# Constant loads at the start of a hybrid decoder layer: sixteen loads on GpSimd against three packed ones on SyncE

## The chip, the cores and the metric

One Trainium2 chip, all eight of its NeuronCores, one launch. The cores run the same program on their own share of the data and exchange nothing. The metric is device time in microseconds (us) of the slowest core, from the start to the end of the execution. Engines are named PE (TensorE), ACT (ScalarE), DVE (VectorE), POOL (GpSimd) and SP (SyncE, which here only issues transfers).

## What is computed

One layer of a decoder, for a prompt of 2048 tokens and for 8 sample tokens with 4096 cached positions each. Model width is 1024.

```python
hp = rms_norm(yp, norm_g[l])
rq, rk, rv, rg, dq, dk, dv, dg = project(hp, w_in[l], pos_p, ...)   # one 1024 x 4096 projection, rotary on q and k
o_ret, S_p = retention_prompt(rq, rk, rv)                            # 4 heads, per-head decay, chunks of 128
o_diff = diff_prompt(dq, dk, dv, lam)                                # 4 heads, two softmax maps each, causal
yp = merge(yp, o_ret, o_diff, rg, dg, ...)                           # per-head norm, silu gate, output projection, residual
```

The sample tokens go through the same projection; their attention runs over gathered cache pages. `lam` is `exp(sum(lambda_q1*lambda_k1)) - exp(sum(lambda_q2*lambda_k2)) + 0.2`. Outputs are the two y, the new keys and values, and the retention states.

## The kernel before

Each core computes keys and values of all 16 prompt tiles (128 rows each) but queries, gates and outputs only of its own 256 rows (two tiles, `TILE_A` and `TILE_B`) and of one sample row (`TILE_S`). The projection is cut into ten column groups of 512, and the work into units (group, tile), about 80 in all, walked in one written-out order by every engine with a loop `for s in range(SLOTS)`. Unit 0 and unit 1 are the group `G_DQ` for tiles A and B, unit 2 is `G_DQ` for the sample row, and units 3 and on are the group `G_D0` for tile 0, tile 1 and so on. Each engine's instruction order is the order of the code, with semaphores between the engines; nothing is reordered by a scheduler.

For each unit, ACT rounds the turned rows of x (`x_raw`) to a high part (`x_hi`), DVE makes the low part (`x_lo`), and PE multiplies three products (hi*hi, hi*lo, lo*hi) for each of eight chunks of 128 into a PSUM bank. There are two banks, `z_bank[u % 2]`. The weights of a group come in four pairs of chunks (`load_w(pair)`, 512 KB each, pairs 0 to 3 for `G_DQ` and 4 to 7 for `G_D0`), and ACT and DVE split them in the same way (`split_w`). A row norm needs the plain rows too (`load_rows(u)`): ACT squares them (`square_rows`), POOL takes the inverse root in eleven small instructions (`row_norms`, through `rsqrt_steps`), and only then ACT may empty a bank, in `keep_d`, whose wait is the one for the inverse roots:

```python
act.wait_ge(z_ready, u + 1)
act.wait_ge(rstd_ready, rstd_batch(u) + 1)
```

ACT's order at slot `s` is: round the first half of the x of the next unit but one (`split_x(NEXT_X[s], 0)`), empty the bank of unit `s - 1` (`keep_d`), split weights, round the second half of x, square rows. At slot 1 it rounds the x of unit 3, called x3 in what follows, then empties the bank of unit 0, then splits weight pairs 4 and 5; at slot 2 it empties unit 1 and splits pairs 6 and 7.

SP issues all large transfers in one queue, in the order of its code. Those ahead of its loop are the two small vectors `norm_g` and `xs`, weights 0, x0, weights 1 to 3, x1, the plain rows of units 0 and 1 (here rows 0 and rows 1), weights 4 and 5, x3, weights 6 and 7. x3 goes to the buffer of x0 and its issue waits for `x_low` to be 2. POOL issues sixteen small constant loads in its own queue right at the start; they all count on the semaphore `consts_in`, for which DVE waits in `setup()` and POOL in the first `head_norms`. Four of them bring the `lambda` vectors and four the norm gains, each broadcast to 128 partitions from a vector in memory.

Of the kernel before, what the change touches and what calls it, by code (L numbers as in the profile page):

```python
# [24 lines left out]
I32 = mybir.dt.int32  # L25
ACT = mybir.ActivationFunctionType
# [15 lines left out]
STEP = P // CORES  # L42
# [13 lines left out]
NROW = NT + 3  # L56
# [123 lines left out]
LOADS = NPAGE // 2  # L180
ROW_BATCHES = [[0, 1], [2], [3, 4], [5]]
T_PER_PAIR, S_PER_PAIR = 6, 12
CONSTS = 16

LATE = 12
KEYS_AT = [FIRST[G_D0] + 3 + (NT - 3) * x // LATE for x in range(LATE)] + [FIRST[G_R0] + 3 + 2 * x for x in range(LOADS - LATE)]
# [79 lines left out]
def shape_constants(core):  # L266

    f = np.float32
    idx = np.arange(P)
    rows = [np.arange(t * P, (t + 1) * P) for t in range(NT)]  # L270
    rows += [CORES * (idx + P * i) + core for i in range(2)] + [np.full(P, PAST)]

    def rope(p, theta, n):
        freqs = f(theta) ** (-np.arange(0, n, 2, dtype=f) / f(n))
        ang = p.astype(f)[:, None] * freqs[None, :]
        return np.concatenate([np.cos(ang), np.sin(ang)], axis=1).astype(f)

# [12 lines left out]
    return {  # L290
        "c_ident": np.eye(P, dtype=f),
        "c_causal": np.where(wide[None, :] <= CORES * idx[:, None] + core, 0.0, MASKED).astype(f),
        "c_ret_mask": (idx[:, None] <= CORES * np.arange(STEP)[None, :] + core).astype(f),
        "c_rope_ret": np.stack(rope_ret),
        "c_rope_diff": np.concatenate([rope(r, 500000.0, 2 * HALF_ROT) for r in rows], axis=1),
        "c_dec_k": np.concatenate(dec_k, axis=1).astype(f),
        "c_dec_q": np.concatenate(dec_q, axis=1).astype(f),
        "c_own": np.concatenate([own_head, own_map], axis=1).astype(f),
        "c_lane": (idx % (P // 2)).astype(np.int32)[:, None],
    }  # L300


def program(nc, io):
# [3 lines left out]
    psum = lambda n, w=512: ctx.enter_context(nc.psum_tensor(f"ps_{n}", [P, w], F32))  # L307


    ident = sb("ident", [P, P])  # L310
    ident_r = sb("ident_r", [P, P], F32R)
    ident_bf = sb("ident_bf", [P, P], BF16)
    ones = sb("ones", [P, P])
    causal = sb("causal", [P, A_UNIT], BF16)
    ret_mask = sb("ret_mask", [P, STEP])
    rope_diff = sb("rope_diff", [P, NROW, 2, HALF_ROT])
    dec_k = sb("dec_k", [P, NT + 1, NH])
    dec_q = sb("dec_q", [P, 3, NH])
    own = sb("own", [P, NH + HC])
    own_head, own_map = own[:, 0:NH], own[:, NH:]  # L320
    norm_g = sb("norm_g_cols", [P, DC])
    xs = sb("xs", [P, DC])
    xs_g = sb("xs_g", [P, DC])
    u_cols = xs
    row_sum = [sb(f"row_sum{i}", [P, 512]) for i in range(2)]
    gqk = sb("gqk", [P, 2, DH])
    gout = sb("gout", [P, 2, P])
    neg_lam = sb("neg_lam", [P, 1])
    lam_s = sb("lam_s", [P, 2])
    pages = sb("pages", [P, LOADS], I32)  # L330
    lane = sb("lane", [P, 1], I32)
# [264 lines left out]
    def _(sp):  # L596
# [71 lines left out]
        for pair in range(1, 4):  # L668
            load_w(pair)
        load_x(1)  # L670
        load_rows(0)
        load_rows(1)
        for pair in range(4, 6):
            load_w(pair)
        load_x(3)
        for pair in range(6, 8):
            load_w(pair)
        tables = 0
        for s in range(-1, SLOTS):
            if s >= 0:  # L680
# [46 lines left out]
    def _(act):  # L727
# [311 lines left out]
    def _(pool):  # L1039
# [48 lines left out]
        def head_norms(b):  # L1088
            us = BATCHES[b]
            n = len(us) * maps_of(b)  # L1090
            if b == 0:
                pool.wait_ge(consts_in, 16 * CONSTS)
                link(pool.tensor_scalar(gqk[:, 0, :], gqk[:, 0, :], -QSCALE, None, ALU.mult))
            pool.wait_ge(ssq_ready, D_INDEX[us[-1]] + 1)
            rows = ROWS_WITH.get(b, [])
            m = n + len(rows)
            y = q_norms[b] if b < 2 else nt_y[:, 0:m]
            if rows:
                pool.wait_ge(nat_squared, nat_index(FIRST[G_D0] + rows[-1]) + 1)
# [65 lines left out]

        link(pool.memset(ones[:], 1.0))
        pool.sem_inc(ones_ready, 1)
        for dst, name in ((ident[:], "c_ident"), (ret_mask[:], "c_ret_mask"),
                          (rope_diff[:].rearrange("p r a f -> p (r a f)"), "c_rope_diff"),
                          (dec_k[:].rearrange("p r h -> p (r h)"), "c_dec_k"), (dec_q[:].rearrange("p r h -> p (r h)"), "c_dec_q"),  # L1170
                          (own[:], "c_own"), (lane[:], "c_lane"), (pages[:], "pages")):
            pool.dma_start(dst, io[name]).then_inc(consts_in, 16)
        for i, name in enumerate(("lambda_q1", "lambda_k1", "lambda_q2", "lambda_k2")):
            pool.dma_start(lam_in[:, i, :], io[name].to_broadcast([P, DH])).then_inc(consts_in, 16)
        for i, name in enumerate(("q_norm_g", "k_norm_g")):
            pool.dma_start(gqk[:, i, :], io[name].to_broadcast([P, DH])).then_inc(consts_in, 16)
        for i, name in enumerate(("ret_out_g", "diff_out_g")):
            pool.dma_start(gout[:, i, :], io[name].to_broadcast([P, P])).then_inc(consts_in, 16)
        for us in ROW_BATCHES[:1]:
            row_norms(us)  # L1180
        gathers = 0
# [43 lines left out]
    def _(dve):  # L1225
# [46 lines left out]
                row_product(g, c)  # L1272

        def setup():
            dve.wait_ge(consts_in, 16 * CONSTS)
            step(dve.tensor_copy(ident_r[:], ident[:]))
            step(dve.tensor_copy(ident_bf[:], ident[:]))
            step(dve.tensor_scalar(gout[:, 1, :], gout[:, 1, :], 1.0 - LAM_INIT, None, ALU.mult))
            link(dve.tensor_tensor(lam_in[:, 0::2, :], lam_in[:, 0::2, :], lam_in[:, 1::2, :], ALU.mult))
            link(dve.tensor_scalar(pages[:], pages[:], float(P // 2), None, ALU.mult))  # L1280
            link(dve.tensor_tensor(pages[:], pages[:], bc(lane[:], [P, LOADS]), ALU.add))
            dve.sem_inc(index_ready, 1)
            dve.sem_inc(setup_done, 1)
            dve.tensor_reduce(lam_s[:], lam_in[:, 0::2, :], AX, ALU.add).then_inc(lam_sum, 1)
# [636 lines left out]
def laid_out(inputs):  # L1921
# [17 lines left out]
        "cache_k": a["cache_k"].reshape(N_PHYS * P, 512),  # L1939
        "cache_v": a["cache_v"].reshape(N_PHYS * P, 512),  # L1940
    }
    shared.update({n: a[n].reshape(1, -1) for n in PARAMS})
    prompt = a["x_prompt"][0]
    maps = []
    for core in range(CORES):
        own = prompt[core::CORES]
        rows = np.concatenate([prompt, own, np.repeat(a["x_sample"][core], P, axis=0)]).reshape(NROW, P, D)
        tiled = rows[:NT + 2].reshape(NT + 2, P, DC, P)
        turned = tiled.transpose(0, 3, 2, 1).reshape(NT + 2, P, D)
        pages = np.repeat(a["page_table"][core].reshape(LOADS, 2).T, P // 2, axis=0)  # L1950
# [28 lines left out]
```

## Time and profile before

| what | value |
|---|---|
| median of 3 executions | 710.28 us (708.38 to 711.94) |
| the profiled execution's own time | 709.58 us |
| its span, slowest core (core 6) | 707.8 us |
| spans of cores 0 to 7 | 705.7, 700.6, 697.5, 705.1, 705.1, 707.4, 707.8, 702.5 us |
| PE, DVE, ACT, POOL busy on core 6 | 86%, 63%, 48%, 44% of the span |

The span is the time from the first to the last instruction on a core. The profiled execution's own time is 1.8 us longer than its longest span. In the timeline rows a line gives start, duration, engine and line, the operation with what it writes and reads, and in brackets how long the engine stood idle just before it and whom it waited for.

### The profile page before, as it was taken

The page shows a single profiled execution, that of the slowest core. Times are in us where ns is not written, and L with a number is a line of the kernel's source. Part 1 is how long each engine was busy: PE and PEld are TensorE (multiplying, and loading weights), DVE is VectorE, ACT ScalarE, POOL GpSimd, SP SyncE. Part 2 cuts the span into 40 slices and gives each one's busy share as a digit, 9 for nine tenths or more (in the row PEclk, how much of TensorE's full clock was granted, in tenths as well). Part 3 has the DMA queues.
Part 4 walks back from the last instruction along what each step waited for, and adds up shares of the span by engine and source line. Part 5 has one row for each costly group of instructions (what it writes and reads, how often), then busy time and mean ns, then how long its engine had stood idle before and what let it go on. Part 6 is the DMA issues. An engine that isn't in the chain of part 4 may idle for free.

```text
span 707.8 us, 9127 instructions; the slowest of 8 cores (697.5 to 707.8 us)
## 1 busy us (share of the span) xinstructions
PE 608.6 (86%) x2873; PEld 472.4 (67%) x2881; DVE 449.4 (63%) x793; ACT 338.5 (48%) x748; POOL 314.2 (44%) x636
## 2 busy tenths in 40 slices
PE   3575879887688999999999999987999899977595
PEld 2454657665556786778877777765778678855483
DVE  3584556688865676686555553365456658588777
ACT  3374347665653533443544445553353334467450
POOL 5267867878843011001237887784000100243314
PEclk9888989999989999999999999999999999989998
DMA  8953596862614342514255756623225111741330
GB/s 165 288 169 126 197 276 199 269 235 78 220 39 152 96 127 72 157 35 158 68 166 163 241 175 206 216 88 90 86 97 162 47 57 63 233 147 50 121 125 30
DMA packets 41196, 100.68 MB, mean 142 GB/s; under 512 B 4502, under 2 KB 18554, under 8 KB 41148
## 3 DMA queue, kind: packets, MB, share of 16 engines
q1 hardware_dynamic: 35884, 82.67, 37.4%
q0 software_dynamic: 5136, 17.39, 8.5%
q8 instruction: 23, 0.38, 0.2%
q14 instruction: 25, 0.20, 0.1%
q10 hardware_dynamic: 128, 0.03, 0.0%
HBM read 90.34 MB, written 9.74 MB: 141 GB/s over the span
## 4 chain that ended last, share of the span: by engine, by line
PE 21%; POOL 14%; DVE 7%; issue 5%; ACT 3%; POOLq 0%; DVEq 0%; ACTq 0%
PE ps_z L1652 4%; PE ps_z L1654 4%; PE ps_z L1653 4%; POOL sb_dk_buf L1110 2%; PE ps_score L1715 2%; DVE sb_row_sum L1255 1%; ACT sb_p_all L940 1%; POOL sb_dk_buf L1109 1%; PE ps_os L1753 1%; POOL sb_sk L1072 1%; PE ps_score L1695 1%; POOL sb_p_all L1072 1%; PE ps_inner L1739 1%; PE ps_score L1706 1%; PE ps_score L1696 1%
## 5 line engine op out<-in xcount | busy, mean ns | idle before, releaser
L1652 PE MATMUL ps_z<-sb_w_hi,sb_x_hi 128*128 128x512 f32 x576 | 249.7, 433 | 29.1 <-DVE sb_x_lo L1233 16.7
L1653 PE MATMUL ps_z<-sb_w_lo,sb_x_hi 128*128 128x512 f32 x576 | 232.3, 403 | 0.0
L1654 PE MATMUL ps_z<-sb_w_hi,sb_x_lo 128*128 128x512 f32 x576 | 232.2, 403 | 0.0
L1233 DVE TENSOR_TENSOR sb_x_lo<-sb_x_raw,sb_x_hi 128x512 fp32r<-128x512 f32 x144 | 107.7, 750 | 101.0 <-ACT sb_x_hi L737 99.3
L1652 PEld LDWEIGHTS ps_z<-sb_w_hi,sb_x_hi 128*128 128x128 f32 x576 | 112.9, 196 | 66.5 <-issue 15.0
L1654 PEld LDWEIGHTS ps_z<-sb_w_hi,sb_x_lo 128*128 128x128 f32 x576 | 112.5, 195 | 26.0
L737 ACT CAST sb_x_hi<-sb_x_raw 128x512 fp32r<-128x512 f32 x144 | 89.1, 620 | 80.8 <-PE ps_z L1654 56.0
L1653 PEld LDWEIGHTS ps_z<-sb_w_lo,sb_x_hi 128*128 128x128 f32 x576 | 113.1, 196 | 19.1
L1137 POOL TENSOR_TENSOR sb_sk<-sb_sk,sb_turned_part 128x128 f32<-128x128 f32 x20 | 10.6, 530 | 130.4 <-DVE sb_turned_part L1324 130.3
L1137 POOL TENSOR_TENSOR sb_sk<-sb_sk,sb_z_sq 128x128 f32<-128x128 f32 x20 | 11.3, 563 | 124.8 <-DVE sb_z_sq L1324 124.4
L864 ACT ACTIVATE sb_p_all<-ps_score,sb_block_stats 128x1024 f32<-128x1024 f32 x24 | 26.8, 1116 | 72.5 <-DVE sb_block_stats L1342 72.5
L1322 DVE TENSOR_TENSOR sb_sk<-sb_kz,sb_table 128x256 f32<-128x256 f32 x40 | 17.2, 430 | 35.1 <-ACT sb_kz L820 32.8
L1342 DVE TENSOR_REDUCE sb_block_stats<-ps_score 128x1 f32<-128x1024 f32 x24 | 29.4, 1224 | 15.4 <-PE ps_score L1698 10.0
L1297 DVE TENSOR_REDUCE sb_ssq<-sb_z_sq 128x4 f32<-128x256 f32 (+1 forms) x37 | 16.3, 439 | 30.3 <-ACT sb_z_sq L794 22.5
L899 ACT COPY sb_kT_r<-ps_turn 128x256 f32<-128x256 f32 x34 | 12.6, 372 | 38.1 <-PE ps_turn L1726 38.1
L886 ACT COPY sb_aT<-ps_score 128x1024 f32<-128x1024 f32 x12 | 12.2, 1015 | 38.8 <-PE ps_score L1706 38.8
L1695 PE MATMUL ps_score<-sb_kT,sb_qT 128*128 128x512 f32 x48 | 24.0, 501 | 6.4 <-DVE sb_o_all L1396 4.3
L846 ACT CAST sb_kT<-ps_inner 128x512 fp32r<-128x512 f32 x32 | 18.9, 592 | 21.0 <-PE ps_inner L1672 20.9
L1753 PE MATMUL ps_os<-sb_sk,sb_v_r 128*128 128x272 f32 (+15 forms) x128 | 23.9, 309 | 3.3 <-DVE sb_sk L1410 3.3
L1672 PE MATMUL ps_inner<-sb_ident_r,sb_split_parts 128*128 128x128 f32 x80 | 10.9, 263 | 18.2 <-DVE sb_split_parts L1333 14.2
L1739 PEld LDWEIGHTS ps_inner<-sb_qT_r,sb_kT_r 128*128 128x128 f32 x128 | 21.1, 198 | 7.4 <-ACT sb_kT_r L899 5.1
L1739 PE MATMUL ps_inner<-sb_qT_r,sb_kT_r 128*128 128x256 f32 (+15 forms) x128 | 23.8, 308 | 2.5 <-ACT sb_kT_r L899 2.5
(313 smaller groups left out, 1131.9 us busy)
## 6 DMA issues: line engine op xcount, KB each, us to landing
sb_x_raw<-x_turned SPq DMA_DIRECT2D x72, 512.0 KB, 4.2
sb_p_all<-x_rows SPq DMA_DIRECT2D x18, 512.0 KB, 5.7
sb_w_raw<-w_all SPq DMA_DIRECT2D x14, 512.0 KB, 6.2
sb_v_d<-w_all SPq DMA_DIRECT2D x12, 512.0 KB, 7.5
sb_p_all<-w_all SPq DMA_DIRECT2D x10, 512.0 KB, 6.8
out_k<-sb_dk_buf SPq DMA_DIRECT2D x16, 256.0 KB
out_v<-sb_v_d SPq DMA_DIRECT2D x8, 512.0 KB
sb_table<-c_rope_ret SPq DMA_DIRECT2D x37, 64.0 KB, 3.8
```

The costliest lines, as they stand in the source:

```text
L737: act.copy(x_hi[n % X_RING][:], x_raw[x % 2][:, 4 * half:4 * half + 4, :]).then_inc(x_high, 1)
L846: act.copy(kT[:, :, t * P:(t + 1) * P], src).then_inc(d_kept, 1)
L864: act.activation(p_all[:, m, u, :], score_bank[:], ACT.Exp, bias=unit_min[:, m, u:u + 1], scale=-1.0, accum_out=sums[:, m, u:u + 1]).then_ ...
L1137: pool.tensor_tensor(y[:, :, 0, :], y[:, :, 0, :], turned[j % 2][:, :, 0, :], ALU.subtract)
L1233: dve.tensor_tensor(x_lo[n % X_RING][:], x_raw[x % 2][:, 4 * half:4 * half + 4, :], x_hi[n % X_RING][:], ALU.subtract).then_inc(x_low, 1)
L1342: dve.tensor_reduce(unit_min[:, m, u:u + 1], score_bank[:], AX, ALU.min).then_inc(min_ready, 1)
L1652: pe.matmul(z[:], hi(c), w_hi[w % W_RING][:], start=(c == 0), stop=False)
L1653: pe.matmul(z[:], hi(c), w_lo[w % W_RING][:], start=False, stop=False)
L1654: last = pe.matmul(z[:], lo(c), w_hi[w % W_RING][:], start=False, stop=(c == DC - 1))
L1695: pe.matmul(dst, qT[:, head, 2 * m, own], keys, start=True, stop=False)
L1739: last = pe.matmul(inner_bank[:, at:(h + 1) * OWN], kT_r[j % 2][:, h, :], qT_r[:, 2 * pair + h, STEP * t:OWN], start=True, stop=True)
L1753: last = pe.matmul(os_bank[h][:, STEP * t:OWN + KEPT], v_r[(j - 6) % 3][:, h * P:(h + 1) * P], sk[j % SK_RING][:, h, STEP * t:OWN + KEPT], ...
```

## The change

The tiles `ident`, `ret_mask`, `rope_diff`, `dec_k`, `dec_q`, `own`, `gqk` and `gout` become slices of one tile `packed` (128 x 924 floats), which the host lays out, the four gains already repeated over the partitions. The page indices and the lane number become one tile `page_lane` (128 x 17), and the four lambda vectors one load of 128 x 256. These three loads move from POOL's queue to SP's, where they stand behind rows 1 and ahead of weights 6. In SP's queue weights 4 and 5 also move ahead of rows 0 and rows 1, and x3 moves behind weights 6 and 7. ACT gets an exponential on a 128 x 2 piece of `ones` as its first instruction.

```diff
-CONSTS = 16
+
+PACKED = [("ident", P), ("ret_mask", STEP), ("rope_diff", NROW * 2 * HALF_ROT), ("dec_k", (NT + 1) * NH), ("dec_q", 3 * NH),
+          ("own", NH + HC), ("q_norm_g", DH), ("k_norm_g", DH), ("ret_out_g", P), ("diff_out_g", P)]
...
-    ident = sb("ident", [P, P])
+    packed = sb("packed", [P, PACKED_WIDTH])
+    part = lambda n, w: packed[:, PACKED_AT[n]:PACKED_AT[n] + w]
+    ident = part("ident", P)
...
-    pages = sb("pages", [P, LOADS], I32)
-    lane = sb("lane", [P, 1], I32)
+    page_lane = sb("page_lane", [P, LOADS + 1], I32)
+    pages, lane = page_lane[:, 0:LOADS], page_lane[:, LOADS:LOADS + 1]
...
         load_x(1)
+        for pair in range(4, 6):
+            load_w(pair)
         load_rows(0)
         load_rows(1)
-        for pair in range(4, 6):
+        sp.dma_start(packed[:], io["c_packed"]).then_inc(consts_in, 16)
+        sp.dma_start(page_lane[:], io["page_lane"]).then_inc(consts_in, 16)
+        sp.dma_start(lam_in, io["lambdas"].rearrange("p (i d) -> p i d", d=DH)).then_inc(consts_in, 16)
+        for pair in range(6, 8):
             load_w(pair)
         load_x(3)
-        for pair in range(6, 8):
-            load_w(pair)
...
+        act.wait_ge(ones_ready, 1)
+        act.activation(lam_s[:], ones[:, 0:2], ACT.Exp)
         act.wait_ge(first_in, 32)
         split_w(0)
...
-                pool.wait_ge(consts_in, 16 * CONSTS)
+                pool.wait_ge(consts_in, 48)
...
-        for dst, name in ((ident[:], "c_ident"), (ret_mask[:], "c_ret_mask"),
-                          (rope_diff[:].rearrange("p r a f -> p (r a f)"), "c_rope_diff"),
-                          (dec_k[:].rearrange("p r h -> p (r h)"), "c_dec_k"), (dec_q[:].rearrange("p r h -> p (r h)"), "c_dec_q"),
-                          (own[:], "c_own"), (lane[:], "c_lane"), (pages[:], "pages")):
-            pool.dma_start(dst, io[name]).then_inc(consts_in, 16)
-        for i, name in enumerate(("lambda_q1", "lambda_k1", "lambda_q2", "lambda_k2")):
-            pool.dma_start(lam_in[:, i, :], io[name].to_broadcast([P, DH])).then_inc(consts_in, 16)
-        for i, name in enumerate(("q_norm_g", "k_norm_g")):
-            pool.dma_start(gqk[:, i, :], io[name].to_broadcast([P, DH])).then_inc(consts_in, 16)
-        for i, name in enumerate(("ret_out_g", "diff_out_g")):
-            pool.dma_start(gout[:, i, :], io[name].to_broadcast([P, P])).then_inc(consts_in, 16)
...
-            dve.wait_ge(consts_in, 16 * CONSTS)
+            dve.wait_ge(consts_in, 48)
```

On SP, from the first weights on, the kernel before has these rows. `sb_x_raw0` is the buffer of x0 and later of x3, `sb_p_all<-x_rows` are rows 0 and 1, and of the `sb_v_d` rows the first is weights 4 and 5, the second weights 6 and 7.

```order
L629 DMA sb_w_raw0<-w_all 128x1024
L601 DMA sb_x_raw0<-x_turned 128x1024
L629 DMA sb_w_raw1<-w_all 128x1024
L629 DMA sb_o_all<-w_all 128x1024 x2
L601 DMA sb_x_raw1<-x_turned 128x1024
L608 DMA sb_p_all<-x_rows 128x1024 x2
L629 DMA sb_v_d<-w_all 128x1024 x2
L601 DMA sb_x_raw0<-x_turned 128x1024
L629 DMA sb_v_d<-w_all 128x1024 x2
```

In the changed kernel the same place has these.

```order
L639 DMA sb_w_raw0<-w_all 128x1024
L611 DMA sb_x_raw0<-x_turned 128x1024
L639 DMA sb_w_raw1<-w_all 128x1024
L639 DMA sb_o_all<-w_all 128x1024 x2
L611 DMA sb_x_raw1<-x_turned 128x1024
L639 DMA sb_v_d<-w_all 128x1024 x2
L618 DMA sb_p_all<-x_rows 128x1024 x2
L685 DMA sb_packed<-c_packed 128x924
L686 DMA sb_page_lane<-page_lane 128x17
L687 DMA sb_scores<-lambdas 128x256
L639 DMA sb_v_d<-w_all 128x1024 x2
L611 DMA sb_x_raw0<-x_turned 128x1024
```

Rows 1 was the eighth large (512 KB) transfer of the queue and is now the tenth; x3 was the eleventh and is the thirteenth, with the three constant loads ahead of it too.

On ACT, the first rows of the kernel before and then of the changed kernel, up to the first x:

```order
L748 ACT_TABLE_LOAD
L748 ACTIVATE sb_w_hi<-sb_w_raw,sb_norm_g_cols 128x512
L737 CAST sb_x_hi<-sb_x_raw 128x512 x2
L748 ACTIVATE sb_w_hi<-sb_w_raw,sb_norm_g_cols 128x512 x3
L748 ACTIVATE sb_w_hi<-sb_o_all,sb_norm_g_cols 128x512 x4
```

```order
L980 ACT_TABLE_LOAD
L980 ACTIVATE sb_lam_s<-sb_ones 128x2
L761 ACTIVATE sb_w_hi<-sb_w_raw,sb_norm_g_cols 128x512
L750 CAST sb_x_hi<-sb_x_raw 128x512 x2
L761 ACTIVATE sb_w_hi<-sb_w_raw,sb_norm_g_cols 128x512 x3
L761 ACTIVATE sb_w_hi<-sb_o_all,sb_norm_g_cols 128x512 x4
```

The table load now hangs on the new exponential and no longer on the first weight split, and it is still the only one in the program.

## Rows read from the trace of the kernel before

**Rows 1.** The page, core 6: the span, and busy time of each engine.
```profile
span 707.8 us, 9127 instructions; the slowest of 8 cores (697.5 to 707.8 us)
PE 608.6 (86%) x2873; PEld 472.4 (67%) x2881; DVE 449.4 (63%) x793; ACT 338.5 (48%) x748; POOL 314.2 (44%) x636
```

**Rows 2.** Timeline of ACT at the start, core 6.
```profile
7.61 1.28 ACT L748 ACT_TABLE_LOAD   x1 [7.61 <-DMA sb_w_raw<-w_all]
...
12.76 1.33 ACT L748 ACTIVATE sb_w_hi<-sb_w_raw,sb_norm_g_cols 128x512 fp32r<-128x512 f32 x2 [1.27 <-DMA sb_w_raw<-w_all]
...
21.42 1.33 ACT L748 ACTIVATE sb_w_hi<-sb_o_all,sb_norm_g_cols 128x512 fp32r<-128x512 f32 x2 [5.78 <-DMA sb_o_all<-w_all]
25.36 0.62 ACT L737 CAST sb_x_hi<-sb_x_raw 128x512 fp32r<-128x512 f32 x1 [2.61 <-DMA sb_x_raw<-x_turned]
...
28.13 1.06 ACT L758 ACTIVATE sb_p_all<-sb_p_all 128x1024 f32<-128x1024 f32 x1 [0.39 <-DMA sb_p_all<-x_rows]
...
33.12 0.62 ACT L737 CAST sb_x_hi<-sb_x_raw 128x512 fp32r<-128x512 f32 x1 [3.84 <-DMA sb_x_raw<-x_turned]
34.97 0.69 ACT L789 ACTIVATE sb_aT<-ps_z,sb_rstd 128x512 f32<-128x512 f32 x1 [1.23 <-POOLq L1086]
```

**Rows 3.** Spans of four cores, with the mean granted clock.
```profile
core 2: 697.5 us, clock 0.955
...
core 5: 707.4 us, clock 0.939
core 6: 707.8 us, clock 0.954
core 7: 702.5 us, clock 0.959
```

**Rows 4.** Timeline of ACT: emptying unit 0, cores 2, 7 and 5.
```profile
30.81 0.69 ACT L789 ACTIVATE sb_aT<-ps_z,sb_rstd 128x512 f32<-128x512 f32 x1 [2.02 <-POOLq L1086]
```
```profile
33.04 0.69 ACT L789 ACTIVATE sb_aT<-ps_z,sb_rstd 128x512 f32<-128x512 f32 x1 [0.20 <-POOLq L1086]
```
```profile
37.86 0.69 ACT L789 ACTIVATE sb_aT<-ps_z,sb_rstd 128x512 f32<-128x512 f32 x1 [2.56 <-POOLq L1086]
```

**Rows 5.** Core 6 by stretch: engines' busy time, granted clock, DMA share, GB/s.
```profile
0.00:6.00 6.00, 0.59 (x2) 0.50 (x2) 0.41 (x3) 0.00 (x0) 4.76 (x13) 1.00 0.42 78
6.00:12.00 6.00, 0.88 (x2) 0.78 (x3) 2.35 (x4) 3.77 (x5) 4.39 (x9) 1.00 1.06 288
12.00:20.00 8.00, 6.01 (x17) 3.77 (x16) 3.16 (x5) 2.67 (x4) 0.00 (x0) 1.00 0.92 131
20.00:36.00 16.00, 10.02 (x30) 7.20 (x30) 9.12 (x13) 6.48 (x12) 5.27 (x16) 0.79 0.97 309
0.00:28.10 28.10, 11.61 (x29) 7.88 (x30) 9.31 (x17) 10.12 (x16) 9.15 (x21) 0.91 0.86 198
0.00:33.10 33.10, 16.61 (x47) 11.87 (x48) 13.68 (x23) 11.27 (x18) 12.21 (x30) 0.90 0.88 218
```

**Rows 6.** Core 6, first 40 us: queues (packets, MB, share of 16 engines); slowest constant load.
```profile
q1 hardware_dynamic: 2589, 8.39, 66.0%
q0 software_dynamic: 528, 0.61, 18.6%
...
sb_gout<-diff_out_g POOLq DMA_DIRECT2D x1, 64.0 KB, 14.7
```

**Rows 7.** Timeline, core 6: POOL's first and last constant load, SP's x3, DVE's setup.
```profile
1.63 0.77 POOL L1172 DMA_DIRECT2D sb_ident<-c_ident  x1 [0.69 <-POOL sb_ones L1166]
...
9.79 0.60 POOL L1178 DMA_DIRECT2D sb_gout<-diff_out_g  x1
...
11.70 0.33 SPq L601 DMA_DIRECT2D sb_x_raw<-x_turned  x1
12.07 4.73 SPq L629 DMA_DIRECT2D sb_v_d<-w_all  x2
...
46.61 0.22 DVE L1276 CAST sb_ident_r<-sb_ident 128x128 fp32r<-128x128 f32 x1
```

**Rows 8.** The same view, 20 to 36 us, cores 4 and 5.
```profile
20.00:36.00 16.00, 9.07 (x30) 7.02 (x30) 9.04 (x13) 5.68 (x11) 4.89 (x13) 0.79 0.97 340
...
20.00:36.00 16.00, 7.92 (x25) 6.02 (x26) 7.67 (x12) 5.35 (x10) 3.20 (x8) 0.68 0.88 268
```

More of the change, by code:

```diff
@@ L182 @@
 T_PER_PAIR, S_PER_PAIR = 6, 12
-CONSTS = 16
+PACKED = [("ident", P), ("ret_mask", STEP), ("rope_diff", NROW * 2 * HALF_ROT), ("dec_k", (NT + 1) * NH), ("dec_q", 3 * NH),
+          ("own", NH + HC), ("q_norm_g", DH), ("k_norm_g", DH), ("ret_out_g", P), ("diff_out_g", P)]
+PACKED_AT = {n: sum(w for _, w in PACKED[:i]) for i, (n, _) in enumerate(PACKED)}
+PACKED_WIDTH = sum(w for _, w in PACKED)
 LATE = 12
@@ L289, in shape_constants @@
     wide = np.arange(A_UNIT)
+    own = np.concatenate([own_head, own_map], axis=1)
+    packed = {
+        "ident": np.eye(P, dtype=f),
+        "ret_mask": (idx[:, None] <= CORES * np.arange(STEP)[None, :] + core).astype(f),
+        "rope_diff": np.concatenate([rope(r, 500000.0, 2 * HALF_ROT) for r in rows], axis=1),
+        "dec_k": np.concatenate(dec_k, axis=1).astype(f),
+        "dec_q": np.concatenate(dec_q, axis=1).astype(f),
+        "own": own,
+    }
     return {
-        "c_ident": np.eye(P, dtype=f),
+        "c_packed": np.concatenate([packed[n] for n, w in PACKED[:len(packed)]], axis=1),
         "c_causal": np.where(wide[None, :] <= CORES * idx[:, None] + core, 0.0, MASKED).astype(f),
-        "c_ret_mask": (idx[:, None] <= CORES * np.arange(STEP)[None, :] + core).astype(f),
         "c_rope_ret": np.stack(rope_ret),
[L295 to L299, printed above, removed]
     }
@@ L314, in program @@
     causal = sb("causal", [P, A_UNIT], BF16)
[L315 to L319, printed above, removed]
+    ret_mask = part("ret_mask", STEP)
+    rope_diff = part("rope_diff", NROW * 2 * HALF_ROT).rearrange("p (r a f) -> p r a f", r=NROW, a=2)
+    dec_k = part("dec_k", (NT + 1) * NH).rearrange("p (r h) -> p r h", h=NH)
+    dec_q = part("dec_q", 3 * NH).rearrange("p (r h) -> p r h", h=NH)
+    own = part("own", NH + HC)
     own_head, own_map = own[:, 0:NH], own[:, NH:]
@@ L325, in program @@
     row_sum = [sb(f"row_sum{i}", [P, 512]) for i in range(2)]
-    gqk = sb("gqk", [P, 2, DH])
-    gout = sb("gout", [P, 2, P])
+    gqk = part("q_norm_g", 2 * DH).rearrange("p (i d) -> p i d", i=2)
+    gout = part("ret_out_g", 2 * P).rearrange("p (i e) -> p i e", i=2)
     neg_lam = sb("neg_lam", [P, 1])
     lam_s = sb("lam_s", [P, 2])
-    pages = sb("pages", [P, LOADS], I32)
-    lane = sb("lane", [P, 1], I32)
+    page_lane = sb("page_lane", [P, LOADS + 1], I32)
+    pages, lane = page_lane[:, 0:LOADS], page_lane[:, LOADS:LOADS + 1]
     w_raw = [sb(f"w_raw{i}", [P, 2, 512]) for i in range(2)]
@@ L1941, in laid_out @@
     }
-    shared.update({n: a[n].reshape(1, -1) for n in PARAMS})
+    params, lambdas = (np.concatenate([np.repeat(a[n].reshape(1, -1), P, axis=0) for n in x], axis=1) for x in (PARAMS[4:], PARAMS[:4]))
+    shared["lambdas"] = lambdas
     prompt = a["x_prompt"][0]
@@ L1950, in laid_out @@
         pages = np.repeat(a["page_table"][core].reshape(LOADS, 2).T, P // 2, axis=0)
-        maps.append({**shared, **shape_constants(core), "w_all": w_all(core), "x_rows": rows,
-                     "x_turned": np.ascontiguousarray(turned), "pages": np.ascontiguousarray(pages),
-                     "xs_cols": np.ascontiguousarray(a["x_sample"][core, 0].reshape(DC, P).T),
+        lane = (np.arange(P) % (P // 2)).astype(np.int32)[:, None]
+        shapes = shape_constants(core)
+        packed = np.ascontiguousarray(np.concatenate([shapes.pop("c_packed"), params], axis=1))
+        maps.append({**shared, **shapes, "c_packed": packed, "page_lane": np.ascontiguousarray(np.concatenate([pages, lane], axis=1)), "w_all": w_all(core), "x_rows": rows,
+                     "x_turned": np.ascontiguousarray(turned), "xs_cols": np.ascontiguousarray(a["x_sample"][core, 0].reshape(DC, P).T),
                      "state": np.ascontiguousarray(a["state_ret"][0, core][:, retention_order(core)])})
```

## The prediction

> **What bounds the kernel now.** I began with the page: PE is busy for 86% of the span, and no other engine comes near that [rows 1]. A change that touches only loads and one ScalarE instruction in the first 40 us can move the end in one way only: by moving the point from which the steady work starts. So I asked two things: what starts that work, and whether a shift there is still there at the end.
>
> For the first I read ACT's timeline at the start [rows 2]. ACT stands still until weights 0 land (7.61), again for weights 1 (12.76), for weights 3 (21.42, after 5.78 us of idling), for x1 (25.36), a little for rows 1 (28.13), for x3 (33.12, after 3.84 us), and last for POOL's inverse roots (34.97). Every one of these but the last is a landing of SP's queue, and the last is a fixed chain behind such a landing: from rows 1 landed (28.13) to unit 0's bank being emptied (34.97) it is 6.84 us. From 34.97 on ACT works through bank 0, weights 4 and 5, bank 1, weights 6 and 7 and two squares. I call the start of that row, L789, the gate.
>
> For the second I compared cores, which run the same program and differ in how fast their transfers came. Core 2 passes the gate at 30.81 and ends at 697.5; core 7 at 33.04 and 702.5; core 6 at 34.97 and 707.8; core 5 at 37.86 and 707.4 [rows 3, 4]. Core 5 against core 2 is 7.05 us later at the gate and 9.9 us later at the end; core 5 against core 7 is 4.82 and 4.9. So a microsecond at the gate is worth 1.0 to 1.4 at the end. I take 1.15, near the lower end, because core 6 ends later than core 5 though it starts earlier: part of the spread has another cause.
>
> **Why the landings are late.** The stretches show it [rows 5]: 288 GB/s from 6 to 12 us, then 131 GB/s from 12 to 20 us with the DMA engines 92% busy, then 309 GB/s. The engines are busy and move little. What is in flight besides SP's queue is POOL's: 0.61 MB took 18.6% of 40 us, that is 7.4 us of all 16 engines, while 8.39 MB in SP's queue took 66.0%, 26.4 us, or 318 GB/s of its own time [rows 6]. The constants' last load, issued at 9.79, took 14.7 us to land, so it was in the air until 24.5 [rows 6, 7]; the weak stretch lies inside.
>
> **The change part by part.**
>
> *Constants off POOL.* Sixteen issues from 1.63 to 10.39 go [rows 7]; POOL's next work is the inverse roots after 28 us, so this alone is worth nothing. What counts is the 7.4 us of DMA time. In SP's queue the same 0.61 MB costs 2.0 us at 309 GB/s. That leaves 5.4 us.
>
> *Order of the queue.* Rows 1 moves from eighth to tenth large transfer, and x3 from eleventh to thirteenth. A large transfer is 0.524 MB, 1.7 us at 309 GB/s, so both are pushed back 3.4 us, and x3 by the constants' 2.0 us as well.
>
> I work out both landings from bytes. By 6 us the core has moved 78 x 6 = 0.47 MB [rows 5]. I keep that and let 309 GB/s run from there. A landing comes after its bytes are through: at 28.1 the core had moved 198 x 28.1 = 5.56 MB, while everything up to rows 1 and the constants is 8 x 0.524 + 0.61 = 4.80 MB, so 0.76 MB or 2.4 us lie between; at 33.1 it is 218 x 33.1 = 7.22 against 11 x 0.524 + 0.61 = 6.38, so 2.7 us [rows 2, 5]. (Queue mates that run ahead on the quicker DMA engines are in this; I keep it.)
>
> Rows 1 after: ten large transfers are 5.24 MB; (5.24 - 0.47) / 0.309 = 15.4 us, so 6 + 15.4 + 2.4 = 23.8. Plus 6.84 gives 30.7 for POOL's part of the gate. x3 after: 13 x 0.524 + 0.61 = 7.43 MB; 6.96 / 0.309 = 22.5, so 6 + 22.5 + 2.7 = 31.2; rounding its first half takes 0.62 [rows 2], so 31.9 (all rounded to a tenth of a us). The gate opens with the later one: 31.9 against 34.97, 3.1 us earlier, and x3 now sets it, no longer POOL's chain.
>
> *Early table load.* The load takes 1.28 us at 7.61, between weights 0 landing and their split [rows 2]. Moved to the first microseconds it is hidden by the wait for weights 0. But ACT idles 1.27 us for weights 1 right after, at 12.76, so the time saved there turns into a longer wait for weights 1. I cost it at nothing; if weights 1 came 2 us sooner the 1.28 us would be real for unit 0, and still nothing for the gate, which waits for x3. The Trainium skill, in "ScalarE: Activation LUTs", section "What ACT_TABLE_LOAD costs", puts a switch at about 2.66 us with the drain; the row has 1.28 and the next instruction at once. By either figure the sum is the same.
>
> *Later need of the constants.* They stand between rows 1 and weights 6, so they land before x3, about 27 us by the same sum; DVE first needs them in its setup at 46.61 [rows 7]. 19 us of cover; nothing. POOL's own wait comes later still.
>
> *SP's issues.* Before, SP was held for 4.73 us over weights 6 and 7, evidently with a full queue [rows 7]; now three more loads stand ahead of them. What is queued behind is x3, rows for units 3 and 4, and the next x. A full queue means that the DMA engines do not lack work, so I cost it at nothing. Weights 6 and 7 move ahead of x3 and are needed 5 us after the gate. x3's issue waits for DVE's low parts of x0, met at 11.70, long before its new turn.
>
> *PE.* It finishes units 0 and 1 sooner and then idles longer. In 20 to 36 us its granted clock is 0.79 [rows 5]; a longer idle stretch makes that lower, but here PE waits for the gate and the loss is hidden.
>
> **Sum.** 3.1 us at the gate, times 1.15, is 3.6 us: 709.58 - 3.6 = 706.0 against the profiled execution's own time, whose span of 707.8 becomes 704.2. That execution lies 0.7 below the median of the three runs, well inside their scatter of 3.6 us; I keep 706.0, which is 0.6% under the median of 710.28. The bounds come from the rate: at 268 GB/s (core 5) x3 lands at 6 + 26.0 + 2.7 = 34.7 and the gate opens at 35.3, 0.3 later than now; at 340 (core 4) it is 6 + 20.5 + 2.7 + 0.6 = 29.8, 5.2 earlier [rows 8].
>
> **The rivals.**
>
> *More is gained.* Nothing but large plain transfers runs at the higher rate. At 340 GB/s the gain is 5.2 x 1.15 = 6.0 us: 703.6. For it: core 4 had this rate over 16 us. Against it: core 5, with the same program, had 268 in that time. Chance 0.2. The Trainium skill, in "DMA: Bandwidth & Descriptors", section "Bandwidth", gives about 358 GB/s for each core when both cores of a memory stack are busy. By that figure x3 would land at about 28.2 and the time would be near 702.5, an estimate; no stretch in these rows reaches it.
>
> *Slower: the weak stretch stays, and x3 is last in the queue.* The constants may only have been in the air during a dip that the eight cores' reading causes. Then 12 to 20 us still moves 131 GB/s: by 20 us 0.47 + 1.73 + 1.05 = 3.25 MB, the other 4.18 MB take 13.5 us at 309, x3 lands at 36.2, the gate opens at 36.8, 1.9 us later than now, and the time is 711.7. It decides from a mean rate after 6 us below 271 GB/s (6.96 MB in 34.4 - 2.7 - 6 = 25.7 us). For it: x3 does get 3.4 us of weights ahead of it. Against it: the engines were 92% busy in the dip, and POOL's 7.4 us fit the missing (309 - 131) x 8 / 309 = 4.6 us plus the 2.0 us that the bytes deserve. Chance 0.12.
>
> *The start is gained and given back.* Later waits, for gathers or for POOL, could absorb it: 709.6. The cores speak against it [rows 3, 4]. Chance 0.13.
>
> **How the numbers follow.** The forecast, x3 at about 31 us and 704 to 708, has 0.5; more gained 0.2; given back 0.13; slower 0.12; 0.05 is left for what I don't see. The range 702.5 to 710.0 takes in the forecast, no change and most of the larger gain, and leaves out the slower case and the far end of the page's figure. A difference of 0.5% (3.5 us) is about what this measurement can tell, and the forecast lies just past it: faster takes three quarters of the forecast's chance and nearly all of the larger gain, 0.56; same 0.36; slower 0.08.
>
> **What would show it.** Right: 12 to 20 us at about 300 GB/s; weights 3 split before 16 us; rows 1 squared near 24 and x3 rounded near 31 us, with L789's counterpart right behind it and no wait for POOL; the slowest core ending near 704. Wrong: the dip still there; x3 after 34 us; or a gate near 31 with spans that don't follow.

## The result and the profile after

Over 20 executions of each, the changed kernel takes 709.17 us (median) and the kernel before 711.67 us. The ratio is 0.9963, 95% interval 0.9945 to 0.998: faster by 0.37%, 2.6 us, with 1.4 to 3.9 us in the interval. That is less than the 0.5% which I took for the least step that can be measured, though with this many executions the interval does not reach 1. Executions in which one die was slowed are left out of every ratio here, and where hardly any others were left no ratio is given.

The profiled execution took 706.14 us, 3.0 below the median of its own 20. Its spans on three of the cores answer to [rows 3]; its slowest core is core 0:

```profile
core 0: 704.4 us, clock 0.948
...
core 2: 703.0 us, clock 0.953
core 3: 697.7 us, clock 0.958
```

ACT's timeline at the start of the changed kernel, core 0, answers to [rows 2]; lines have moved, L761 is the weight split, L750 the rounding of x, L771 the squares, L802 the emptying of a bank:

```profile
0.74 1.28 ACT L980 ACT_TABLE_LOAD   x1 [0.74 <-PEq L1970]
...
13.74 1.34 ACT L761 ACTIVATE sb_w_hi<-sb_o_all,sb_norm_g_cols 128x512 fp32r<-128x512 f32 x2 [0.52 <-DMA sb_o_all<-w_all]
16.11 0.62 ACT L750 CAST sb_x_hi<-sb_x_raw 128x512 fp32r<-128x512 f32 x1 [1.02 <-DMA sb_x_raw<-x_turned]
...
22.55 1.06 ACT L771 ACTIVATE sb_p_all<-sb_p_all 128x1024 f32<-128x1024 f32 x1
...
30.70 0.62 ACT L750 CAST sb_x_hi<-sb_x_raw 128x512 fp32r<-128x512 f32 x1 [6.99 <-DMA sb_x_raw<-x_turned]
31.23 0.68 ACT L802 ACTIVATE sb_aT<-ps_z,sb_rstd 128x512 f32<-128x512 f32 x1
```

Weights 3 are split at 13.74 (21.42 before), x1 is rounded at 16.11 (25.36), rows 1 squared at 22.55 (28.13). Then ACT stands idle for 6.99 us, waiting for x3 alone, and empties the bank with no wait for POOL. On the average of the eight cores x3 is rounded at 30.9 us where it was 32.3, far less of a gain than weights 3, x1 and rows 1 show.

The stretches of the same core answer to [rows 5]:

```profile
0.00:6.00 6.00, 0.59 (x2) 0.50 (x2) 0.41 (x3) 1.65 (x3) 0.39 (x5) 1.00 0.50 130
...
12.00:20.00 8.00, 7.74 (x30) 6.01 (x30) 6.59 (x11) 3.77 (x7) 0.00 (x0) 1.00 0.97 290
20.00:36.00 16.00, 5.33 (x17) 2.86 (x15) 8.12 (x13) 7.61 (x14) 5.25 (x24) 0.74 0.75 259
```

The dip from 12 to 20 us (131 GB/s on core 6, 99 to 244 over the eight cores) is gone: 290 GB/s here, and 278 to 309 over the eight cores by the same view. The last row is low because the queue runs dry: DMA share 0.75, and nothing moves on this core from 36 to 40 us.

Averaged over the eight cores, the gate opened at 34.4 us before (30.8 to 37.9) and at 31.4 after (29.6 to 32.8). A mark further on is where DVE scales the queries of units 0 and 1. DVE's timeline has it at 55.56 in the kernel before, core 6, and at 51.81 in the changed kernel, core 0:

```profile
55.56 1.23 DVE L1305 TENSOR_TENSOR sb_aT<-sb_aT,sb_block_stats 128x1024 f32<-128x1024 f32 x1 [1.71 <-POOLq L1106]
```

```profile
51.81 1.23 DVE L1309 TENSOR_TENSOR sb_aT<-sb_aT,sb_block_stats 128x1024 f32<-128x1024 f32 x1 [1.71 <-POOLq L1121]
```

Averaged over the eight cores it is at 52.0, and it was at 55.0 before: the 3.0 us are still there.

### The profile page after: what moved, and what is told of

The parts are those of the page before. It is cut to its first block and busy times, and to the rows that moved or that the text cites. A ratio compares the mean times of both kernels' runs of the same rounds, so it can differ in the third digit from the quotient of the medians.

```text
span 704.4 us, 9123 instructions; the slowest of 8 cores (697.7 to 704.4 us)
## 1 busy us (share of the span) xinstructions
PE 609.9 (87%) x2881; PEld 475.1 (67%) x2881; DVE 448.1 (64%) x793; ACT 338.3 (48%) x749; POOL 300.7 (43%) x620
## 5 line engine op out<-in xcount | busy, mean ns | idle before, releaser
L1237 DVE TENSOR_TENSOR sb_x_lo<-sb_x_raw,sb_x_hi 128x512 fp32r<-128x512 f32 x144 | 105.9, 738 | 104.9 <-ACT sb_x_hi L750 103.3
L750 ACT CAST sb_x_hi<-sb_x_raw 128x512 fp32r<-128x512 f32 x144 | 89.1, 620 | 82.3 <-PE ps_z L1658 58.3
L1152 POOL TENSOR_TENSOR sb_sk<-sb_sk,sb_turned_part 128x128 f32<-128x128 f32 x20 | 10.6, 530 | 129.6 <-DVE sb_turned_part L1328 129.4
L1346 DVE TENSOR_REDUCE sb_block_stats<-ps_score 128x1 f32<-128x1024 f32 x24 | 29.4, 1224 | 15.8 <-PE ps_score L1702 10.4
L1676 PEld LDWEIGHTS ps_inner<-sb_ident_r,sb_split_parts 128*128 128x128 f32 x80 | 8.6, 145 | 27.2 <-DVE sb_split_parts L1337 21.3
L1640 PE MATMUL ps_z<-sb_row_sum,sb_ones 128*128 128x512 f32 x20 | 14.1, 806 | 14.5 <-ACT sb_z_sq L807 9.3
```

Source lines behind the costliest of these rows:

```text
L750: act.copy(x_hi[n % X_RING][:], x_raw[x % 2][:, 4 * half:4 * half + 4, :]).then_inc(x_high, 1)
L1152: pool.tensor_tensor(y[:, :, 0, :], y[:, :, 0, :], turned[j % 2][:, :, 0, :], ALU.subtract)
L1237: dve.tensor_tensor(x_lo[n % X_RING][:], x_raw[x % 2][:, 4 * half:4 * half + 4, :], x_hi[n % X_RING][:], ALU.subtract).then_inc(x_low, 1)
L1346: dve.tensor_reduce(unit_min[:, m, u:u + 1], score_bank[:], AX, ALU.min).then_inc(min_ready, 1)
L1676: last = pe.transpose(inner_bank[:, i * P:(i + 1) * P].bitcast(F32R), src, ident_r[:])
```

## The experiments

All times are ratios to the kernel before, measured beside it on the same chip. Two marks are read in the trace of one execution of each kernel and averaged over eight cores: the gate and that second mark. Theories: A, the end moves one for one with the start; B, later waits absorb it; C, the broadcast reads make the dip; D, sixteen loads on GpSimd make it, whatever they read.

**Packed loads, old order.** The changed kernel with this queue:

```diff
         load_x(1)
-        for pair in range(4, 6):
-            load_w(pair)
         load_rows(0)
         load_rows(1)
+        for pair in range(4, 6):
+            load_w(pair)
+        load_x(3)
+        for pair in range(6, 8):
+            load_w(pair)
         sp.dma_start(packed[:], io["c_packed"]).then_inc(consts_in, 16)
         sp.dma_start(page_lane[:], io["page_lane"]).then_inc(consts_in, 16)
         sp.dma_start(lam_in, io["lambdas"].rearrange("p (i d) -> p i d", d=DH)).then_inc(consts_in, 16)
-        for pair in range(6, 8):
-            load_w(pair)
-        load_x(3)
```

> The three packed loads and the early exponential as in the changed kernel, but the queue keeps the order of before (rows 0 and 1, weights 4 and 5, x3, weights 6 and 7) and the packed loads come last. Bytes at 0.30 MB per us: rows 1 lands at 20.8 and x3 at 26.4, so the gate (emptying unit 0) opens at 27 to 28 us, about 4 us before the changed kernel's 31.4 (mean of its cores). Theory A, the end moves with the gate, 0.85 us for each: ratio to the kernel before about 0.991. Theory B, later waits absorb a start shift beyond the first few us: ratio about 0.996, as the changed kernel.

Gate 26.2, second mark 46.9, ratio 0.9882 (0.9849 to 0.9915), 8.4 us faster. The gate came 1 to 2 us sooner than I expected, and each us of it was worth 1.0 and not 0.85. For the time of the slowest core that is theory A, and B falls (the average core gains less, below). The changed kernel's own queue order, with the packed loads ahead of x3, costs it about 5.8 us of what the packed loads give.

ACT's timeline of this kernel, core 4, shows x3 and POOL's roots now ending close together:

```profile
19.22 1.06 ACT L771 ACTIVATE sb_p_all<-sb_p_all 128x1024 f32<-128x1024 f32 x1 [1.34 <-DMA sb_p_all<-x_rows]
...
24.16 0.62 ACT L750 CAST sb_x_hi<-sb_x_raw 128x512 fp32r<-128x512 f32 x1 [3.79 <-DMA sb_x_raw<-x_turned]
25.70 0.69 ACT L802 ACTIVATE sb_aT<-ps_z,sb_rstd 128x512 f32<-128x512 f32 x1 [0.92 <-POOLq L1101]
```

**Order only.** The kernel before, sixteen loads on GpSimd, with the changed order:

```diff
         load_x(1)
+        for pair in range(4, 6):
+            load_w(pair)
         load_rows(0)
         load_rows(1)
-        for pair in range(4, 6):
-            load_w(pair)
-        load_x(3)
         for pair in range(6, 8):
             load_w(pair)
+        load_x(3)
```

> The kernel before with only SP's order changed: weights 4 and 5 ahead of rows 0 and 1, x3 last; sixteen constants still on GpSimd. x3 is pushed back by two transfers, 3.4 us; mean gate 34.4 before, now about 36. Theory A: 1.3 to 2 us slower, ratio 1.002 to 1.003. Theory B: no difference, 1.000. The dip in GB/s from 12 to 20 us stays in both.

Gate 37.3, second mark 57.9, ratio 1.0023 (1.0004 to 1.0042), 1.6 us slower. The sign is A's, and the size is what I expected of it, though the gate moved more in this one profile (2.9 us) than the time did (0.3 to 3.0 us in the interval). Its dip is still there, 128 to 190 GB/s from 12 to 20 us on all cores.

**x3 early.** Packed loads, queue x1, rows 0, rows 1, x3, weights 4 to 7, packed loads:

```diff
         load_x(1)
-        for pair in range(4, 6):
-            load_w(pair)
         load_rows(0)
         load_rows(1)
+        load_x(3)
+        for pair in range(4, 6):
+            load_w(pair)
+        for pair in range(6, 8):
+            load_w(pair)
         sp.dma_start(packed[:], io["c_packed"]).then_inc(consts_in, 16)
...
-        for pair in range(6, 8):
-            load_w(pair)
-        load_x(3)
```

> The changed kernel with the queue order x1, rows 0, rows 1, x3, weights 4 to 7, packed loads last. x3 lands at about 23, rows 1 at 21, so POOL's inverse roots set the gate, at 26 to 27.5 us, 4 to 5 us before the changed kernel. Theory A: ratio 0.990 to 0.992. Theory B: 0.996. If weights 4 to 7 come too late for ACT behind the gate, it ends like the first kernel of this set.

Gate 26.3, second mark 46.9, ratio 0.9895 (0.9863 to 0.9926), 7.5 us faster. x3 was rounded 3.6 us sooner than in the first experiment, on the average of the cores, and bought nothing, because POOL's roots now set the gate (core 4):

```profile
21.03 0.62 ACT L750 CAST sb_x_hi<-sb_x_raw 128x512 fp32r<-128x512 f32 x1 [0.70 <-DMA sb_x_raw<-x_turned]
25.95 0.69 ACT L802 ACTIVATE sb_aT<-ps_z,sb_rstd 128x512 f32<-128x512 f32 x1 [4.30 <-POOLq L1101]
```

**No early exponential.** The changed kernel without it:

```diff
-        act.wait_ge(ones_ready, 1)
-        act.activation(lam_s[:], ones[:, 0:2], ACT.Exp)
```

> The changed kernel without the exponential at ACT's start; the table load returns to the first weight split. Weights 0 are split 1.3 us later, the gate waits for x3 and stays at 31 us: same time as the changed kernel, ratio 0.996 to the kernel before, by theory A and B alike. If the early table load carried the gain, 0.998 or more.

Gate 32.0, ratio 0.9951 (0.9931 to 0.997), not to be told from the changed kernel's 0.9963. The early load carries nothing.

**Four kernels read by their first 36 us only.** No ratio came out of this set: the vectors repeated in memory, the sixteen loads last on SyncE, the packed loads on GpSimd, and the early exponential alone. Three of the four are timed further down, and there their gates are within about half a us of those read here. The packed loads on GpSimd have no time at all.

The first is the kernel before, with the vectors laid out as 128 rows by the host:

```diff
-            pool.dma_start(lam_in[:, i, :], io[name].to_broadcast([P, DH])).then_inc(consts_in, 16)
+            pool.dma_start(lam_in[:, i, :], io[name]).then_inc(consts_in, 16)
...
-    shared.update({n: a[n].reshape(1, -1) for n in PARAMS})
+    shared.update({n: np.ascontiguousarray(np.repeat(a[n].reshape(1, -1), P, axis=0)) for n in PARAMS})
```

> The kernel before, but the eight lambda and gain vectors are already repeated over 128 partitions in memory, so the loads are plain: still sixteen, still on GpSimd, still beside the first weights, queue order of before. Theory C, the broadcast reads of one address make the dip: the 12 to 20 us stretch rises to about 290 GB/s, the gate opens at 28 us or so (0.6 MB beside the weights costs 2 us), ratio to before about 0.991. Theory D, sixteen small loads on GpSimd's queue are dear whatever they read: dip and gate as before, 34 us, ratio 1.000.

The dip is gone: 293 to 357 GB/s from 12 to 20 us over the cores. Gate 30.5, later than the 28 that I expected. C stands. D falls as to the dip, though not wholly (below).

This one moves all sixteen issues from GpSimd's code to SyncE's, behind weights 7 (one of its four lines is shown):

```diff
+            sp.dma_start(dst, io[name]).then_inc(consts_in, 16)
...
-            pool.dma_start(dst, io[name]).then_inc(consts_in, 16)
```

> The sixteen loads of the kernel before, unpacked and with their broadcasts, issued by SyncE behind weights 7; nothing else changed. Both theories say the gate opens at 26 to 27 us, since nothing stands beside the first weights, if it is the place of the constants that matters: ratio 0.988 to 0.989, as with packed loads last. If their dear bytes then hold up rows 3 and 4 (ACT squares them about 8 us behind the gate), 2 to 5 us of it come back: 0.991 to 0.995.

Gate 26.2: with nothing beside the first weights it opens as early as with packed loads.

And this one, from the changed kernel, moves the three packed loads to GpSimd's start (the first of the three is shown):

```diff
-        sp.dma_start(packed[:], io["c_packed"]).then_inc(consts_in, 16)
...
+        pool.dma_start(packed[:], io["c_packed"]).then_inc(consts_in, 16)
```

> The changed kernel with its three packed loads issued by GpSimd at the start, SyncE's order as changed. The bytes ahead of x3 are the same 7.4 MB, so x3 and the gate stay at 31 us: ratio 0.996. If GpSimd's queue in itself is dear, the gate moves to 33 us or more: 0.998 to 1.000.

Gate 30.6, against the changed kernel's 31.4. Rows 1 is squared at 25.3 us, on the average of the cores, against 23.0: the 0.61 MB now lie ahead of it, and they push it back by 2.3 us, about what the bytes cost (2.0 us at 309 GB/s). Three packed loads on GpSimd's queue are not dear.

The last is the kernel before with the early exponential:

```diff
+        act.wait_ge(ones_ready, 1)
+        act.activation(lam_s[:], ones[:, 0:2], ACT.Exp)
         act.wait_ge(first_in, 32)
```

> The kernel before with the early exponential alone. Weights 0 are split 1.3 us sooner and ACT waits that much longer for weights 1; the gate stays at 34 us: ratio 1.000. If the table load were on the path: 0.998.

Gate 34.9; the kernel before had 34.4.

**Rows before weights 2.** Against the first experiment: rows 0 and 1 go ahead of weights 2, x3 goes ahead of weights 4, and ACT takes the squares between weight chunks 3 and 4:

```diff
         load_w(0)
         load_x(0)
-        for pair in range(1, 4):
-            load_w(pair)
-        load_x(1)
+        load_w(1)
         load_rows(0)
         load_rows(1)
+        load_w(2)
+        load_w(3)
+        load_x(1)
+        load_x(3)
         for pair in range(4, 6):
             load_w(pair)
-        load_x(3)
...
-        for n in range(1, DC):
+        for n in range(1, 4):
+            split_w(n)
+        for x in range(2):
+            square_rows(x)
+        for n in range(4, DC):
             split_w(n)
...
-            for x in {0: [0, 1], 1: [], 2: [3, 4]}.get(s, [s + 2] if s + 2 < NROW else []):
+            for x in {0: [], 1: [], 2: [3, 4]}.get(s, [s + 2] if s + 2 < NROW else []):
```

> Packed constants last, and the queue goes weights 0, x0, weights 1, rows 0, rows 1, weights 2 and 3, x1, x3, weights 4 to 7; ACT squares rows 0 and 1 between weight chunks 3 and 4. POOL's inverse roots should be ready at 21 to 22 us and x3 land near 22, so the gate opens at about 22.6; weights 4 and 5 land at 24 and 26 and hold ACT behind it, so the work after it starts some 3 us before that of the kernel with packed loads last in the old order (gate 26.2). Theory A, one for one: ratio to the kernel before 0.984 to 0.986. Theory B, gains beyond some size are absorbed: 0.988, as that kernel.

Gate 23.2, but the second mark 47.5 and the ratio 0.9895 (0.9863 to 0.9927), nearer to theory B's 0.988 than to A's 0.984 to 0.986. The gate came 3 us sooner than in the first experiment and the second mark 0.6 later. DVE's timeline, core 7, shows what lies between:

```profile
24.06 3.34 DVE L1264 SCALAR_TENSOR_TENSOR sb_row_sum<-sb_o_all,sb_xs_g,sb_row_sum 128x512 f32<-128x512 f32 x4
27.32 0.68 DVE L1242 TENSOR_TENSOR sb_x_lo<-sb_x_raw,sb_x_hi 128x512 fp32r<-128x512 f32 x1
27.92 0.68 DVE L1306 TENSOR_REDUCE sb_ssq<-sb_z_sq 128x8 f32<-128x512 f32 x1
28.52 2.73 DVE L1249 SCALAR_TENSOR_TENSOR sb_w_lo<-sb_v_d,sb_norm_g_cols,sb_w_hi 128x512 fp32r<-128x512 f32 x4
```

There is no bracket in these rows: DVE does not idle. The sums of the sample row (L1264) are done at 23.54 in the first experiment, ahead of the gate; here they end at 27.40, 4.9 us behind it, and stand in the way of the low parts. ACT still waits a little for weights 4 here (0.48 us), so DVE's work is the larger part of the new bound. That it is the whole of it is not shown: no run moves those sums.

**The sixteen loads last, again.** The same kernel as above, timed.

> The same as the first kernel with sixteen unpacked loads last on SyncE, whose times could not be compared; its trace had the gate at 26.2 us (mean of the cores) and no dip. One for one from 34.4: 0.988 to 0.990. If the broadcasts, now behind weights 7, hold up rows 3 and 4: 0.991 to 0.995.

Gate 26.4, as early as with packed loads, but second mark 51.6 and ratio 0.9955 (0.9928 to 0.9982), 3.2 us faster and not 8. The 5 us are lost behind the gate. By stretch, core 4, and ACT's wait in it:

```profile
20.00:28.00 8.00, 5.65 (x24) 4.44 (x23) 5.98 (x9) 3.43 (x7) 5.44 (x17) 0.96 0.97 310
28.00:36.00 8.00, 5.96 (x12) 3.48 (x12) 7.73 (x13) 6.01 (x11) 3.52 (x7) 0.50 0.16 37
```
```profile
41.34 1.06 ACT L769 ACTIVATE sb_p_all<-sb_p_all 128x1024 f32<-128x1024 f32 x1 [7.33 <-DMA sb_p_all<-x_rows]
```

From 28 to 36 us the sixteen engines of this core are 16% busy and 37 GB/s move, and ACT waits 7.33 us for rows 3. Core 4 is one of the worst: over the eight cores the stretch has 37 to 202 GB/s, and ACT's longest wait for these rows is 1.5 to 8.4 us. The last broadcast was issued at 28.73 and took 10.6 us to land, and rows 3, issued behind it, came at about 41. So a dip travels with the broadcasts. (The Trainium skill, "DMA: Bandwidth & Descriptors", section "Queues, rings and completion order", says that each engine takes a queue's descriptors in ring order; the trace agrees with it, as rows 3 landed about 2 us after that broadcast.) There is a second part that no run here separates: sixteen issues hold SyncE, so on this core rows 3 are issued at 29.21, and at 17.90 in the first experiment.

**The vectors repeated in memory, again.** The same kernel as above, timed.

> The same as the first kernel with vectors repeated in memory, whose times could not be compared; its trace had the dip gone and the gate at 30.5 us. With 0.9 to 1.0 us for each us at the gate: 3.5 to 3.9 us, ratio 0.9945 to 0.995. Theory D (dear whatever they read): 1.000.

Gate 31.0, second mark 51.8, ratio 0.995 (0.9927 to 0.9972), 3.6 us faster. The queues over the first 40 us, core 3, answer to [rows 6]:

```profile
q1 hardware_dynamic: 2592, 8.40, 67.8%
q0 software_dynamic: 528, 0.61, 6.9%
```

The same 528 packets and 0.61 MB take 6.9% of 40 us on this core, where they took 18.6% on core 6. Cores differ, and these two are not alike: averaged over the eight it is 7.9%, 3.2 us, against 17.1%, 6.8 us (12.5% to 19.8%). Only the source changed, from one row read 128 times to 128 rows. So the broadcasts, 0.33 MB of it, had been dear by 3.7 us of DMA time. In the kernel before, the three cores on which POOL's queue took the least (12.5% to 15.8%) are also the three with the earliest gates (30.8 to 33.0 us; the others 35.0 to 37.9).

But the gate is still 4.8 us behind the packed loads in the old order, more than the 3.2. The squares of rows 1 say the same, 24.2 us against 19.5. Three packed loads on GpSimd with the same bytes cost rows 1 only 2.3 us. So what remains goes with sixteen loads of short rows, and not with the bytes or with GpSimd's queue as such; why they cost more than their DMA time is not shown.

**The early exponential, again.** The same kernel as above, timed.

> The same as the first kernel with the early exponential alone, whose times could not be compared; its trace had the gate at 34.9 us against 34.4 before. Ratio 1.000; 0.998 if the table load were on the path.

Gate 35.1, second mark 55.7, ratio 1.002 (1.0 to 1.0041). No gain from it alone. (The Trainium skill, "ScalarE: Activation LUTs", section "What ACT_TABLE_LOAD costs", has 1283 ns for the load itself, and the trace agrees with 1.28 us. It adds a drain at each switch; nothing of one shows at this first load, which starts at 0.74 on core 0 and whose next instruction follows at 2.04.)

**All together.** Time differences are (ratio - 1) x 711.

| kernel | gate, us | second mark, us | shift of the mark | time, us |
|---|---|---|---|---|
| before | 34.4 | 55.0 | | |
| order only | 37.3 | 57.9 | +2.9 | +1.6 |
| early exponential alone | 35.1 | 55.7 | +0.7 | +1.4 |
| changed, no exponential | 32.0 | 52.6 | -2.4 | -3.5 |
| changed | 31.4 | 52.0 | -3.0 | -2.6 |
| vectors repeated in memory | 31.0 | 51.8 | -3.2 | -3.6 |
| sixteen loads last on SyncE | 26.4 | 51.6 | -3.4 | -3.2 |
| rows before weights 2 | 23.2 | 47.5 | -7.5 | -7.5 |
| x3 early | 26.3 | 46.9 | -8.1 | -7.5 |
| packed loads, old order | 26.2 | 46.9 | -8.1 | -8.4 |

A line through zero has the slope 0.98 from the shift of the second mark to the time: what the eight cores have won on average by then is still there in the time, one for one, and it is not multiplied. From the gate itself no such line holds, as two kernels show that lose 3.7 and 4.6 us between the marks (rows before weights 2, sixteen loads last).

Two things limit this. The time is that of the slowest core, and the mark an average; by its latest core the changed kernel's mark moved from 58.4 to 53.4, 5.0 us, and its time 2.6. And the spans averaged over all eight cores of the same executions moved less than the times: by 6.7, 6.2 and 5.6 us in the three best kernels, with marks of 8.1, 8.1 and 7.5. Over the eight kernels for which that average can be compared the slope is 0.77. So about a quarter is given back on the average core, and the slowest core gains more than the average one because the cores end closer together. Where the quarter goes is not shown.

The best version is the packed loads in the old order, with 702.77 us (median) against 711.01; by the ratios it beats the changed kernel too, 0.9882 with a highest bound of 0.9915 against 0.9963 with a lowest bound of 0.9945.

## Why the prediction was wrong

**What bounds the kernel, and why the landings are late.** Right. The start moves the end, the weak stretch was the constants', and it went with them.

**Constants off POOL, 5.4 us of DMA time.** Near, on one core's figure. I took core 6 alone, with 7.4 us for the sixteen loads; the average of the cores is 6.8. The packed loads in the old order open the gate 8.2 us earlier: 6.8 are this DMA time, and 1.4 I cannot place. What I had not seen is which of the sixteen were dear. I counted 0.61 MB as one lump; 3.7 us of it were the broadcasts.

**Order of the queue.** Right as to the landings. I had rows 1 landing at 23.8, and its square starts at 23.0 on the average of the cores; x3 landing at 31.2, and its rounding starts at 30.9; the gate at 31.9, and it opened at 31.4, set by x3 and not by POOL. Part of that is luck: I kept core 6's 0.47 MB for the first 6 us, where the average of the cores was 0.60 before and is 0.67 after, and 309 GB/s from there, which was 294 up to 20 us. The two misses are 0.2 MB each, 0.7 us, and cancel. Against the packed loads in the old order x3 is rounded 6.1 us later (24.8 there), where my push of 3.4 for two transfers and 2.0 for the constants makes 5.4. The gates are 5.2 apart, because in the old order POOL's roots end behind x3 on most cores.

**Early table load, later need of the constants, SP's issues, PE.** The early load was nothing, as costed. The first use of the constants waited for no load. SyncE was held 3.75 us over x3's issue, without harm to x3. PE's granted clock from 20 to 36 us fell to 0.74 on the core shown; from the gate to the second mark it is 20.6 us before and after, so the loss stayed hidden that far.

**The sum.** This is the step that failed, in two of its terms.

The larger is the base. I set the sum against the profiled execution's 709.58 and dismissed the 0.7 us to the median of three runs as scatter. The median of 20 is 711.67, 2.1 us above that execution. The 3.6 us that I forecast are not far from the 2.6 measured, but taken from the measured base my 706.0 is a gain of 5.7.

The other is the factor 1.15 from gate to end. I took it from pairs of cores: 7.05 us at the gate against 9.9 us at the end. The cores of the changed kernel still show such a pair: core 3 passes the gate at 29.57 and core 2 at 32.82, 3.25 apart, and their spans are 697.7 and 703.0, 5.3 apart. Yet from kernel to kernel the slope is 0.98 for the time and lower for the average span. Two cores of one execution may differ by more than their start; what that is, is not shown. I had named another cause and still kept a factor above 1. With 0.98 the 3.1 us at the gate are 3.0, within the interval of 1.4 to 3.9 us.

Of the 3.2 us between my 706.0 and the measured 709.17, 2.1 are the base and 0.6 the two values of the gain (3.6 against 3.0); 0.5 is the rest, in the scatter. The profiled execution of the changed kernel took 706.14 and its slowest core 704.4, almost exactly my 706.0 and 704.2. That is luck of the same kind: it too lies below its median, by 3.0 us, and against the median of 20 the forecast is missed. I should have forecast a ratio of 0.996 and called it the same; I gave "same" 0.36 and "faster" 0.56.

**The rivals.** *More is gained* did not happen: x3 landed as 309 GB/s has it. The Trainium skill's 358 GB/s for each core ("DMA: Bandwidth & Descriptors", section "Bandwidth") had x3 at about 28.2 us; on the average it was rounded at 30.9, and the measurement decides. *Slower, the weak stretch stays* fell with the dip, but its second half, x3 last in the queue, was true and dear: together with the constants ahead of it, 5.2 us at the gate. *Gained and given back* did not happen in the profiled executions: 3.0 us at the gate, 3.0 at the second mark, and 2.9 where ACT copies the first turned outputs for the output projection (660.4 us against 663.3, averaged over the cores). Over many executions a part of it is true of the average core, as the slope of 0.77 says, and not of the slowest.

## What to carry to other kernels

A load that decides when work starts should stand in the queue by the order in which its users stand, not by kind: here one late x gave back 5.2 of 8.2 us. Count the bytes ahead of it; that sum came within a microsecond here, with two small misses that cancelled. For the end, carry a shift of the start at most one for one, whatever the cores of one execution suggest, and look for a second bound behind the start: two kernels here lost 3.7 and 4.6 us behind the gate. Set a forecast of half a percent against the median of many runs, or give it as a ratio.

## What the hardware showed that I had not expected

A broadcast read, one row of 256 to 512 bytes taken by 128 partitions, is far dearer than its bytes. Eight such loads, 0.33 MB, cost 3.7 us of all sixteen DMA engines, on the average of the cores, more than the same loads from 128 separate rows. When they stand last in the queue, ahead of nothing but the next rows, the core moves 37 to 202 GB/s for 8 us, and on the worst its engines are 16% busy. Beside other transfers it looks different: in the kernel before, core 6 had its engines 92% busy at 131 GB/s. Why the reads are slow is not shown here.
